# Cached values weighed and summed on TensorE, with two pooling gate tiles moved to the front

## The edit

The separate second loop is gone: all eight gate and pool tiles are in `PART_A`. Gate tiles 6 and 7 are computed among the `u` tiles, and their sigmoids are kept in `merged[:, 6]` and `merged[:, 7]`, where the pool tile later multiplies in place. Keys are summed and values loaded at other steps. For the values, VectorE and GpSimd do nothing any more: TensorE multiplies each page by its column of weights and accumulates four pages per token and head. `up` and the buffers behind it are moved to another address.

```diff
-PART_A = [("u", 0), ("u", 1), ("grp", 0), ("u", 2), ("grp", 1), ("u", 3), ("grp", 2), ("gate", 0), ("grp", 3),
-          ("pool", 0), ("gate", 1), ("pool", 1), ("gate", 2), ("pool", 2),
-          ("gate", 3), ("pool", 3)]
-N_A = 4
-REDUCE_AT = (1, 3, 5, 7, 9, 10, 11, 13)
+PART_A = [("u", 0), ("u", 1), ("gate", 6), ("grp", 0), ("u", 2), ("gate", 7), ("grp", 1), ("u", 3), ("grp", 2),
+          ("gate", 0), ("grp", 3), ("pool", 0), ("gate", 1), ("pool", 1), ("gate", 2), ("pool", 2), ("gate", 3), ("pool", 3),
+          ("gate", 4), ("pool", 4), ("gate", 5), ("pool", 5), ("pool", 6), ("pool", 7)]
+N_EARLY = 6
+REDUCE_AT = (2, 4, 5, 7, 9, 11, 12, 13)
+OWN_AT, SCORES_AT, SELECT_AT = 5, 14, 15
+VALUES_AT = (16, 16, 17, 18, 19, 20, 21, 22)
+TAIL_AT = 10
+V_LOAD_AT = REDUCE_AT[6:] + VALUES_AT[:6]
...
+        def gate_place(n):
+            return chunks(gate if n < N_EARLY else merged[:, n])
...
-            def cached_values(i, slot):
-                pe.wait_ge(s_vs, VS * (2 * i + slot + 1))
+            def cached_values(b):
+                pe.wait_ge(s_vout, 2)
+                pe.wait_ge(s_pg[b % 2], PG_K + 16 * PAGES * (b // 2 + 1))
                 for h in range(HEADS):
-                    mm = pe.matmul(ps[:, 6, bass.ds((2 * i + slot) * HEADS + h, 1)], kv_pg[:, slot, 0, h * P:(h + 1) * P],
-                                   ones[:, 0:1], start=True, stop=True)
+                    col = b * HEADS + h
+                    for g in range(PAGES):
+                        mm = pe.matmul(ps[:, 6, col:col + 1], kv_pg[:, b % 2, g, h * P:(h + 1) * P], a_all[:, g, col:col + 1],
+                                       start=(g == 0), stop=(g == PAGES - 1))
                 mm.then_inc(s_v, 1)
...
-            for i in range(0, DEC // 2):
-                product(gate_tile(i), h_hi, h_lo, KT)
-                cached_values(i, 0)
-                product(pool_tile(i), y_hi, y_lo, NG)
-                cached_values(i, 1)
+                for b in range(DEC):
+                    if VALUES_AT[b] == s_:
+                        cached_values(b)
...
-            def sigmoid(t):
+            def sigmoid(t, place=None):
                 tile_done(act, t)
-                act.activation(chunks(gate), psum_set(t[1]), ACT.Sigmoid).then_inc(s_free[t[1]], 1)
+                act.activation(chunks(gate) if place is None else place, psum_set(t[1]), ACT.Sigmoid).then_inc(s_free[t[1]], 1)
...
-            def weigh_values(i, slot):
-                b = 2 * i + slot
-                dve.wait_ge(s_pg[slot], PG_K + 16 * PAGES * (i + 1))
-                dve.tensor_tensor(*weighing(b, slot, 0), ALU.mult).then_inc(s_vs, 1)
-            def sum_values(i, slot):
-                b = 2 * i + slot
-                dve.wait_ge(s_vp, PAGES // 2 * (b + 1))
-                dve.wait_ge(s_vs, VS * b + 1)
-                dve.tensor_tensor(kv_pg[:, slot, 0:2], kv_pg[:, slot, 0:2], kv_pg[:, slot, 2:4], ALU.add).then_inc(s_vs, 1)
-                dve.wait_ge(s_vs, VS * b + 2)
-                dve.tensor_tensor(kv_pg[:, slot, 0], kv_pg[:, slot, 0], kv_pg[:, slot, 1], ALU.add).then_inc(s_vs, 1)
...
-                    for g in range(PAGES // 2, PAGES):
-                        pool.tensor_tensor(*weighing(2 * i + slot, slot, g, 1), ALU.mult).then_inc(s_vp, 1)
```

More of the change, by code:

```diff
@@ L45 @@
 RAW_QKV = 16 * HEADS
-PART_A = [("u", 0), ("u", 1), ("grp", 0), ("u", 2), ("grp", 1), ("u", 3), ("grp", 2), ("gate", 0), ("grp", 3),
-          ("pool", 0), ("gate", 1), ("pool", 1), ("gate", 2), ("pool", 2),
-          ("gate", 3), ("pool", 3)]
-N_A = 4
-REDUCE_AT = (1, 3, 5, 7, 9, 10, 11, 13)
-S_LOOP = len(PART_A)
-L_LOOP = S_LOOP - NG
-S_ATTN = S_LOOP + 2 * (KT - N_A)
+PART_A = [("u", 0), ("u", 1), ("gate", 6), ("grp", 0), ("u", 2), ("gate", 7), ("grp", 1), ("u", 3), ("grp", 2),
[7 more added lines that the diff above has]
+V_LOAD_AT = REDUCE_AT[6:] + VALUES_AT[:6]
+S_ATTN = len(PART_A)
 S_OUT = S_ATTN + 2 * KT
@@ L168, in decoder_layer @@
     x1_chunks = x1.rearrange("p k (c n) -> p k c n", c=NCH)
-    up, a = put("up", [P, PAD + TOK], F32, r3)
+    up, a = put("up", [P, PAD + TOK], F32, r2 + 8 * PAGES * D)
     win, a = put("win", [P, 2, PAD + SEQ], F32, a)
@@ L306, in decoder_layer @@
         s_osd, s_diag, s_rbc = sem("os_diag"), sem("diag_ready"), sem("r_bc_ready")
-        s_prod2, s_vs, s_vp = sem("k_products_dve"), sem("v_steps"), sem("v_products")
+        s_prod2 = sem("k_products_dve")
         s_sel = sem("selectors_in")
@@ L362, in decoder_layer @@
         PG_K = 16 * (PAGES + 1) * DEC // 2
[L363 to L369, removed]
         SET = (3, 0)
@@ L389, in later @@
             return s_half, s_par, s_half - NG // 2, s_par
[L391 to L395, removed]
+        at = {(kind, n): t for s_, kind, n, t in part_a()}
+        tile_at = [s_ for s_, kind, n, t in part_a() if kind != "grp"]
+        def gate_place(n):
+            return chunks(gate if n < N_EARLY else merged[:, n])
         def ga_tile(n):
@@ L582, in _ @@
             n_gate = OFF_G // P
[L583 to L608, removed]
+            l0 = (S_ATTN - NG) // 2
@@ new lines, in store_tail, with load_values @@
+            def store_tail():
+                sp.wait_ge(s_tailc, 1)
+                sp.dma_start(new_pool_p[0, 0], tail_st[0:BUF]).then_inc(s_out, 16)
+                sp.dma_start(new_pool_s[0, :, BUF - 1], tail_st[BUF:BUF + DEC]).then_inc(s_out, 16)
+            def load_values(b):
+                if b < 2:
+                    sp.wait_ge(s_kred, DEC - 1 + b)
+                else:
+                    sp.wait_ge(s_v, b - 1)
+                load_pages(b, b % 2, cache_v)
+            before = -1
@@ new lines, in _ @@
+            for l in range(4, 2 * l0 + 2):
+                freed = tile_at[l - 4]
+                for b in range(2, DEC):
+                    if before <= REDUCE_AT[b - 2] < freed:
+                        load_keys(b)
+                for b in range(DEC):
+                    if before <= V_LOAD_AT[b] < freed:
+                        load_values(b)
+                if before <= TAIL_AT < freed:
+                    store_tail()
+                if l < 2 * l0:
+                    load_a(l)
+                elif l == 2 * l0:
+                    load(l0, 0, w_in0, KT, n_gate + KT)
+                else:
+                    load(l0, 1, w_attn, KT, 0)
+                before = freed
@@ L609, in _ @@
             sp.wait_ge(s_out, 48)
             sp.dma_start(x_smp[0:DEC], xs_).then_inc(s_xs, 16)
[L611 to L617, removed]
             for j in range(HEADS // 2):
+                sp.wait_ge(s_v, DEC - 1 if j == 0 else DEC)
@@ L869, in tail_transpose @@
             def tail_transpose(g):
-                pe.wait_ge(s_free[(0, 1, 1, 1)[g]], (1, 1, 2, 3)[g])
+                tile_out(pe, at["u", g])
                 n = BUF + DEC
@@ L889, in select_weights, with last_rows_ready @@
                 pe.matmul(bank_o[:, 256:320], ones_a[:], sel[:], start=True, stop=True).then_inc(s_sela, 1)
-            def cached_values(i, slot):
-                pe.wait_ge(s_vs, VS * (2 * i + slot + 1))
+            def cached_values(b):
+                pe.wait_ge(s_vout, 2)
+                pe.wait_ge(s_pg[b % 2], PG_K + 16 * PAGES * (b // 2 + 1))
                 for h in range(HEADS):
-                    mm = pe.matmul(ps[:, 6, bass.ds((2 * i + slot) * HEADS + h, 1)], kv_pg[:, slot, 0, h * P:(h + 1) * P],
-                                   ones[:, 0:1], start=True, stop=True)
+                    col = b * HEADS + h
+                    for g in range(PAGES):
+                        mm = pe.matmul(ps[:, 6, col:col + 1], kv_pg[:, b % 2, g, h * P:(h + 1) * P], a_all[:, g, col:col + 1],
+                                       start=(g == 0), stop=(g == PAGES - 1))
                 mm.then_inc(s_v, 1)
+            def last_rows_ready():
+                tile_out(pe, at["grp", NG - 1])
             pe.wait_ge(s_atlo, 12 * HEADS)
@@ L904, in _ @@
                     product(t, h_hi, h_lo, KT, between={1: last_head_out, 3: state_transposes} if s_ == 1 else None)
+                    if kind == "u":
+                        tail_transpose(n - 1)
                 elif kind == "grp":
-                    tail_transpose(n)
+                    if n == NG - 1:
+                        tail_transpose(n)
                     pe.wait_ge(s_pllo, n + 1)
@@ L911, in _ @@
                 else:
-                    product(t, y_hi, y_lo, NG, s_free[0] if n == 0 else None, 2)
-                if s_ == 3:
+                    if n == 0:
+                        for g in range(NG - 1):
+                            tile_out(pe, at["grp", g])
+                    product(t, y_hi, y_lo, NG, between={NG - 2: last_rows_ready} if n == 0 else None)
+                if s_ == OWN_AT:
                     own_transposes()
-                if s_ == S_LOOP - 2:
+                if s_ == SCORES_AT:
                     score_transposes()
-                if s_ == S_LOOP - 1:
```

(59 more changed lines are left out.)

## What the kernel has to compute

```python
h = rms_norm(x)
z = h @ w_in                        # [u 512 | q | k | v | gate_pool 1024 | gate_attn 1024]
pooled = window_mean(u) - u         # 4 groups, windows 2, 4, 8, 16
y = grouped(pooled, w_grp) * scale
# sample tokens b, heads h, two softmax maps over the cached rows and the own row
a = softmax(q1 k1) - lam * softmax(q2 k2)
o[b, h] = sum_rows a[b, h, row] * cache_v[page_table[b], row, h]   + own row
merged = sigmoid(gate_pool) * (y @ w_pool) + sigmoid(gate_attn) * (norm(o) @ w_attn)
x = x + merged @ w_o                # then an MLP and a last norm
```

## Where the time went without the edit

| what | value |
|---|---|
| median of three runs | 1807.38 us (1803.74 to 1808.53) |
| the profiled execution's own time | 1804.2 us |
| span of its trace | 1802.1 us |
| TensorE busy | 1732.2 us (96%) |
| VectorE busy | 1063.7 us (59%) |
| ScalarE busy | 630.3 us (35%) |
| GpSimd busy | 238.7 us (13%) |
| mean granted TensorE clock | 0.984 |
| the pooling stage | about 567 to 806 us of the span |

### One profiled run, no edit

The page is one execution under the profiler, slowest core; times in us unless marked ns, Lnnn a source line. Parts: engine busy times, 40 slices in busy tenths (PEclk is TensorE's granted clock), DMA queues, the critical chain, the costliest instruction groups (busy, mean ns, idle before and its releaser), DMA issues.

```text
span 1802.1 us, 29197 instructions
## 1 busy us (share of the span) xinstructions
PE 1732.2 (96%) x11812; PEld 1670.6 (93%) x11812; DVE 1063.7 (59%) x1716; ACT 630.3 (35%) x1282; POOL 238.7 (13%) x284
## 2 busy tenths in 40 slices
PE   7999999999979788999999999999999999999997
PEld 6889889888958788999999999999999999999997
DVE  5677777777765997864223447454546363636364
ACT  4455545555543221113112445232414141414142
POOL 3212221221210555440000000000000000000001
PEclk9999999999988899999999999999999999999999
DMA  6201220220221665553112321202111111112012
GB/s 193 62 25 48 71 60 13 72 60 18 66 65 46 224 218 194 183 192 117 47 48 71 94 59 48 69 27 71 47 48 48 47 48 48 57 38 71 25 58 95
DMA packets 136524, 139.12 MB, mean 77 GB/s; under 512 B 6720, under 2 KB 114176, under 8 KB 136383
## 3 DMA queue, kind: packets, MB, share of 16 engines
q1 hardware_dynamic: 135239, 133.07, 23.6%
q10 hardware_dynamic: 1152, 4.19, 0.6%
HBM read 120.29 MB, written 17.18 MB: 76 GB/s over the span
## 4 chain that ended last, share of the span: by engine, by line
PE 79%; DVE 10%; issue 4%; POOL 3%; DMA 2%; ACT 2%; SPq 1%; DVEq 0%; ACTq 0%
PE ps L1051 20%; PE ps L761 18%; PE ps L989 18%; PE ps L673 13%; PE ps L728 3%; PE ps L695 2%; PE ps L718 1%; DVE w_lo L1435 1%; DVE mx L1486 1%; POOL kv_pages L2093 1%; POOL kv_pages L2099 1%; DMA q_bc<-q_sample_scratch 1%; POOL o_rstd L2071 1%; DMA kv_pages<-in_cache_v 1%; DVE kv_pages L1751 1%
## 5 line engine op out<-in xcount | busy, mean ns | idle before, releaser
L1943 DVE TENSOR_TENSOR x<-ps,x 128x1032 f32<-128x1032 f32 x64 | 78.9, 1233 | 223.4 <-PE ps L1051 223.4
L673 PE MATMUL ps<-w_hi,h_hi 128*128 128x384 f32 (+1 forms) x576 | 201.9, 351 | 4.1 <-DVE w_lo L1435 3.7
L673 PE MATMUL ps<-w_hi,h_lo 128*128 128x384 f32 (+1 forms) x576 | 195.6, 340 | 0.0
L673 PE MATMUL ps<-w_lo,h_hi 128*128 128x384 f32 (+1 forms) x576 | 194.9, 338 | 0.0
L1051 PE MATMUL ps<-ff_lo,m_hi 128*128 128x344 f32 x768 | 162.9, 321 | 0.0
L1051 PE MATMUL ps<-ff_hi,m_lo 128*128 128x344 f32 x768 | 162.4, 320 | 0.0
L1051 PE MATMUL ps<-ff_hi,m_hi 128*128 128x344 f32 x768 | 162.1, 319 | 0.0
L1051 PEld LDWEIGHTS ps<-ff_lo,m_hi 128*128 128x128 f32 x768 | 129.1, 188 | 0.0
L1051 PEld LDWEIGHTS ps<-ff_hi,m_hi 128*128 128x128 f32 x768 | 128.3, 188 | 0.0
L1051 PEld LDWEIGHTS ps<-ff_hi,m_lo 128*128 128x128 f32 x768 | 128.2, 188 | 0.0
L1107 ACT ACTIVATE prob<-ps,nbias 128x256 f32<-128x256 f32 (+7 forms) x128 | 95.1, 743 | 83.8 <-DVE nbias L1489 81.4
(11 more groups left out here) (258 smaller groups left out, 3978.8 us busy)
## 6 DMA issues: line engine op xcount, KB each, us to landing
w_raw<-in_w_in SPq DMA_DIRECT2D x44, 512.0 KB, 5.4
kv_pages<-in_cache_k SPq DMA_DIRECT2D x32, 512.0 KB, 5.4
kv_pages<-in_cache_v SPq DMA_DIRECT2D x32, 512.0 KB, 5.0
m_pair<-in_w_up SPq DMA_DIRECT2D x16, 1024.0 KB, 5.5
m_down<-in_w_down SPq DMA_DIRECT2D x16, 1024.0 KB, 5.0
out<-kv_st SPq DMA_DIRECT2D x16, 512.0 KB
x_in<-in_x_prompt SPq DMA_DIRECT2D x8, 512.0 KB, 5.3
attention_out_scratch<-oT_st ACTq DMA_DIRECT2D x8, 512.0 KB, 2.7
```

The lines of the kernel that those rows point to most:

```text
L673: mm = pe.matmul(bank[0:n, 0:3 * P], a[:, kt, toks(t)], w[:, :, kt, :], start=(kt == 0 and m == 0), stop=(kt == KT - 1 and m == 2))
L1943: dve.tensor_tensor(x1_chunks[:, n], psum_set(n % 2), x1_chunks[:, n], ALU.add).then_inc(s_xadd, 1)
```

## Forecast, written ahead of the run

TensorE was taken to set the pooling stage's end: 44 us of added products, less 17 of waits and 5 of low clock, plus 6 of new low clock, gave 28 us more, so 1835 us, between 1816 and 1860.

## Measured

Run time went up by 4.4%.

The changed kernel takes 1886.13 us (1882.78 to 1886.73, four runs) against 1807.95 us of the kernel before beside it: a ratio of 1.044, 95% interval 1.0423 to 1.0456, or 78 us more. The direction was forecast; the size was not, and the time lies above the range.

What follows compares the result with a forecast made beforehand.

Steps and rivals of the forecast that it cites:

- The added products: Values on TensorE: four pages instead of one add 5.1 to 5.9 us for each of eight tokens, 41 to 47, say 44 us.
- The new low clock: Longer one-column runs on TensorE: a net 6 us more over eight tokens, after a 0.65 clock stretch that lost 2.8 us.
- The durations of the steps: One token's value products on TensorE: 16 records in 1.69 to 1.96 us, becoming 6.8 to 7.8 us with four pages.
- The waits and the low clock returned: Pooling stage on TensorE: 17 us of waits return, 12 of them through early gate tiles; 5 us of low clock may too.
- the freed VectorE and GpSimd time: Weighing and adding leave VectorE and GpSimd, mostly off the path: TensorE waited for that only 5.3 us.

## Review

### Why the prediction was right in its direction and wrong in its size

The main cause: the values are now multiplied in unbroken runs of one-column matmul records, 64 for a token (128 in the first run, which holds two tokens), in which a 128x128 weight load serves one column of data. In each of the seven runs TensorE's granted clock falls from 1.00 to 0.50. It stays there for the rest of the run and for the first microseconds of the next wide product. With the same products moving 64 columns instead of one, the clock stayed at 1.00 in and behind the runs, and the kernel took 1845 instead of 1886 us. Of the 78 us that the change cost, 38 are this clock, give or take 5; about 40 are the added records at the full clock, with the new order. With the values alone moved to TensorE, in the old order of tiles, 71 of the 78 us were there.

The prediction was 28 us: 44 us for the added products, less 17 us of waits and 5 us of low clock returned, plus 6 us of new low clock. Point by point:

- The added products, 41 to 47 us. Right as a count at the full clock: with 64 columns moved the steps of the eight tokens took 14.24 + 6 x 7.09 = 56.8 us; before, at one page a token, they were 8 x 1.69 to 1.96, or 14 to 16 us, so the difference is about 42 us.
- The new low clock, 6 us. This is the step that failed. The prediction saw the sign, a clock of 0.65 in the 8 us behind a value step, but allowed 6 us for all eight tokens, for the time behind a step alone. In fact the clock falls in every long run, and in the run itself. The runs took 80.6 us, against 56.8 us with 64 columns moved, which is 24 us; five pool products behind them took 40.5 against 28.5 us and two gate products 27.0 against 22.8 us, which is 16 us more. By the trace that is 40 us, by the times 38. One step in the kernel before was already slow in itself, behind a wait of 1.80 us: 16 records took 2.37 us, with a clock of 0.80 in 747 to 750 us, and the pool product behind it 8.46 us (the chain of before: start us, us, what):

```profile
747.48 2.37 PE ps L895 x16
749.84 8.46 PE ps L761 x36
```

- The durations of the steps came from runs of 16 records (0.11 to 0.12 us each), and were multiplied by four as if the clock at the end of a run were that of its start. The first 37 records took 3.7 us, 0.10 us each; 20 later ones took 4 us.
- The waits and the low clock returned, 22 us. This failed too. Next to nothing came back. With only one page multiplied, so that the runs stayed short, the new order took 1810.8 us against 1805.5 us; 8.3 us of that kernel are a late page load and the low clock behind it, which the changed kernel does not have, so by this estimate about 3 us came back. And put on top of the values alone, the new order took the loss from 71 to 78 us. The two gate tiles moved forward did fill a gap (TensorE is now busy for all of the 16 us from 590 to 606 us, at clock 1.00, where it had been busy for 9.19 us), and the stage paid it back later: from 652 to 703 us it is busy for 39.40 us at a clock of 0.87, where it had been busy for 46.85 us at 0.97. The key sum of the fourth token now stands behind the pooling of the last `u` tile and ends at 662.9 us instead of 648.8 us. From there the slot of its keys turns over in about 25 us (load, GpSimd product, sum), as it did before, so the last key sum ends at 713.3 instead of 701 us, and TensorE waits 10.0 us for it.

These rows of the chain after (start us, us, what) show that turn, from sum to sum; the `q_bc` transfer stands for the load:

```profile
658.49 4.43 DVE sc_all L1661
...
667.32 6.90 DMA q_bc<-q_sample_scratch
674.29 9.09 POOL kv_pages L2053 x3
683.47 4.43 DVE sc_all L1661
...
692.52 8.12 DMA q_bc<-q_sample_scratch
700.71 8.03 POOL kv_pages L2053 x3
708.83 4.43 DVE sc_all L1661
```

- That the freed VectorE and GpSimd time is worth little fits the runs: with the values alone moved, VectorE and GpSimd were freed of the whole weighing, the 5.3 us of waits for it were gone, and the kernel still took 1876.4 us. What the freed time alone is worth was not measured.

The Trainium skill, "TensorE: Matmul & The Clock Gate", section "What's actually happening", says that a gate lets through half or all of the clock pulses by how busy the array has lately been, giving 1.2 or 2.4 GHz. The traces agree on the two levels, 0.50 and 1.00. They add that the clock can fall while the records fill every microsecond: TensorE was busy for 4.00 of 4.00 us from 738 us on, where the clock fell to a mean of 0.58, and again for the next 4 us at 0.50. The same page's section "LDWEIGHTS (loading the stationary operand)" puts a load at its columns divided by 1.2, in ns; for 128 columns that is an estimate of 107 ns. The rows agree at the full clock, where a record with its load took 0.105 to 0.111 us, and not at the lower one, where it took 0.20 us.

### What to carry to other kernels

A busy TensorE is not a fast one: before sums or reductions are moved onto it as products with one column, look at the granted clock of the stretch, and price a long run at the lower level, together with the wide products behind it. A short run's duration must not be scaled up without that. And when a stage's gap is filled, follow the next chain in it, here the turn of the key buffers, for it may take the gain back.

### What the runs showed of the hardware

- Moving 64 columns instead of one through the same weights took 0.111 instead of 0.105 us a record at the full clock (64 records in 7.09 us, against 16 in 1.68 us), and saved 38 us over the kernel: the clock held at 1.00.
- With the one-column products spread among the wide ones, 16 records behind every 9 wide matmuls held a clock of 1.00 from 724 to 745 us; when the same mixture began at 0.50, after a wait of 11.4 us, it ran 24 us at that level. With 8 or 16 records behind every 9 it held 1.00 from 800 to 860 us.
- The fall is not tied to a wait: the first run of the changed kernel began right behind a wide product at clock 1.00, without idle time, and was at 0.50 from 742 us on.
